# The first projection's z and sums of squares, the gates of the recurrent layer and the joins of the delta rule: other products, other loads

### What is the reference?

```python
# layer 0
proj = x @ w_in                                  # 1024 x 1024 by 1024 x (768 + 1536 + 512 + 8)
aq, ak, av, bqkv, bz, bbeta, ba = split(proj)
q = rope(aq, positions); k = rope(ak, positions) # (x1*cos - x2*sin, x2*cos + x1*sin) per head of 64
qkv = silu(causal_conv(bqkv, conv_w))
bq, bk, bv = split(qkv)
bq = l2norm(bq) * 128 ** -0.5; bk = l2norm(bk)   # x * rsqrt(sum(x * x) + 1e-6), heads of 128
...
t_inv = triangular_solve(eye + lower, eye)       # per head and chunk of 64 frames
...
o = o * rsqrt(mean(o * o) + 1e-6) * norm_g * silu(z)   # z = bz
# layer 1
xg, xr = split(h @ w_in)
xr = causal_conv(xr, conv_w) + conv_b
r = sigmoid(xr @ w_a + b_a); i = sigmoid(xr @ w_x + b_x)   # four blocks of 256 x 256
a = exp(-8 * r * softplus(-lam)); b = sqrt(1 - a * a) * (i * xr)
y = gelu(xg) * scan(a, b)
```

### What was edited?

- z is made by three single-pass products for each full one. The weights are split by ACT and DVE, and x is split quarter by quarter while the narrow tiles run, in place of chunk by chunk after z; the z weights are loaded ahead of the constants.
- The rotary halves are swapped by four transfers within SBUF per chunk, in place of a product with a permutation; the sign moves into the angles' constants.
- The sums of squares are two single-pass products with rounded ones: ACT rounds the squares, DVE takes the low half, and PE waits for it.
- The gates of the recurrent layer become three single-pass products each; ACT and DVE split the branch and the gate weights, pair by pair. The layer's first two weight chunks are loaded during the combination before it, and its idle products go from 5 to 2.
- The joins use blocks of 64 rows and columns in place of 128 with zeros, and the keys for the second join are read in place; C6 and its loads go.

```diff
+        w_z, w_z_lo = m.sb_both("w_z", [P, KC, HALF], scope=scope)
+        w_z_hi = bkq_r[:, 0, :, :].rearrange("p h (a w) -> p (h a) w", w=HALF)
...
+        x_hi_parts = [(slice(0, 5), m.h_r[:, 3:8, :]), (slice(5, KC), x_rest)]
+        x_hi = [m.h_r[:, 3 + c, :] for c in range(5)] + [x_rest[:, c, :] for c in range(3)]
...
+        sq_hi = m.h_r[:, 2, :]
+        sq_lo = w_z_lo[:, 2:6, :].rearrange("p (s a) b -> p s (a b)", s=2)
...
+                def turn_halves(n):
+
+                    sp.wait_ge(evac, 2 * NT + n + 1)
+                    if n >= 2:
+                        sp.wait_ge(fin, n - 1)
+                    for b in range(4):
+                        to, of = SUB * b, SUB * (b ^ 1)
+                        sp.dma_start(sq[to:to + SUB, n % 2, :], raw[of:of + SUB, n % 2, CONV - 1:]).then_inc(s_rot[n % 2], 16)
+
                 for n in range(N_CH):
...
+                    if 2 <= n < N_QK + 2:
+                        turn_halves(n - 2)
...
+                    cols = slice(t * P, (t + 1) * P)
+                    if t % 2 == 0:
+                        if g < NT:
+                            pe.wait_ge(s_x[t // 2], 16)
+                        else:
+                            pe.wait_ge(x_split, t + 2)
...
-                        mm = pe.matmul(ps[:, g % 4, 0:n], hT[:, c, t * P:(t + 1) * P], w[:, c, :],
-                                       start=(c == 0), stop=(c == KC - 1))
+                        if g == NT:
+                            pe.wait_ge(z_split, c + 1)
+                        if g < NT:
+                            mm = pe.matmul(ps[:, g % 4, 0:P + 8], hT[:, c, cols], w_vs[:, c, :], start=(c == 0), stop=(c == KC - 1))
+                        else:
+                            mm = three(pe, ps[:, g % 4, :], (x_hi[c][:, cols], x_lo[:, c, cols]),
+                                       (w_z_hi[:, c, :], w_z_lo[:, c, :]), c == 0, c == KC - 1)
                     mm.then_inc(proj, 1)
...
-                        if n == 0:
-                            pe.wait_ge(x_split, c + 1)
...
+                    if n < 13:
+                        pe.wait_ge(sq_split, n - N_QK + 1)
...
-                        lhs = m.c(C_PERM) if n < N_QK else m.c(C_ONES)
                         for u in range(2):
-                            rhs = (raw[:, n % 2, CONV - 1 + u * HALF:CONV - 1 + (u + 1) * HALF] if n < N_QK
-                                   else sq[:, n % 2, u * HALF:(u + 1) * HALF])
-                            mm = pe.matmul(ps[:, b + u, :], lhs, rhs, start=True, stop=True)
+                            cols = slice(u * HALF, (u + 1) * HALF)
+                            pe.matmul(ps[:, b + u, :], ones[:], sq_hi[:, cols], start=True, stop=False)
+                            mm = pe.matmul(ps[:, b + u, :], ones[:], sq_lo[:, n % 2, cols], start=False, stop=True)
...
-                    if n:
+                    if n > N_QK:
                         after(n - 1)
...
+                    if g < NT and g % 2 == 0:
+                        q = g // 2
+                        cols = slice(2 * q * P, 2 * (q + 1) * P)
+                        act.wait_ge(s_x[q], 16)
+                        for chunks, high in x_hi_parts:
+                            act.activation(high[:, :, cols], hT[:, chunks, cols], ACT.Copy).then_inc(x_taken, 1)
+                    if g == NT - 2:
+                        for c in range(KC):
+                            act.wait_ge(s_wz[c // 4], 16)
+                            act.activation(w_z_hi[:, c, :], w_z[:, c, :], ACT.Copy).then_inc(z_taken, 1)
...
                             act.activation(sq[:, n % 2, :], bkq[:, kq, i, :], ACT.Square).then_inc(silu, 1)
+                            act.wait_ge(silu, n - N_QK + 1)
+                            if n > N_QK:
+                                act.wait_ge(post, n - N_QK)
+                            act.activation(sq_hi, sq[:, n % 2, :], ACT.Copy).then_inc(sq_taken, 1)
...
+                for q in range(4):
+                    cols = slice(2 * q * P, 2 * (q + 1) * P)
+                    v.wait_ge(proj, 2 * q + 2)
+                    for k, (chunks, high) in enumerate(x_hi_parts):
+                        v.wait_ge(x_taken, 2 * q + k + 1)
+                        take_low(v, x_lo[:, chunks, cols], hT[:, chunks, cols], high[:, :, cols]).then_inc(x_split, 1)
+                    if q == 2:
+                        for c in range(KC):
+                            v.wait_ge(z_taken, c + 1)
+                            take_low(v, w_z_lo[:, c, :], w_z[:, c, :], w_z_hi[:, c, :]).then_inc(z_split, 1)
...
-                for c in range(KC):
-                    v.wait_ge(x_taken, c + 1)
-                    take_low(v, x_lo[:, c, :], hT[:, c, :], x_hi[c]).then_inc(x_split, 1)
...
+                    if n < N_QK:
+                        v.wait_ge(s_rot[n % 2], 64 * (n // 2 + 1))
+                    else:
+                        v.wait_ge(post, n - N_QK + 1)
...
-                        steps.link(v.tensor_tensor(halves(tmp), both, halves(sin), ALU.mult))
+                        steps.link(v.tensor_tensor(tmp, sq[:, n % 2, :], sin, ALU.mult))
...
+                    if N_QK <= n < 13:
+                        v.wait_ge(sq_taken, n - N_QK + 1)
+                        take_low(v, sq_lo[:, n % 2, :], sq[:, n % 2, :], sq_hi).then_inc(sq_split, 1)
...
+        BLOCKS_64 = [slice(0, C), slice(C, P)]
+        UPPER, LOWER = BLOCKS_64
+        part = lambda b, rows, hd: ps[rows, b, hd * C:(hd + 1) * C]
+        parts = lambda b, rows: ps[rows, b, 0:H * C].rearrange("p (h w) -> p h w", w=C)
...
                     for hd in range(H):
-                        mm = pe.matmul(head(XB(t), hd), C5[:, j, hd], T[:, j, hd], start=True, stop=True)
+                        for rows in BLOCKS_64:
+                            mm = pe.matmul(part(XB(t), rows, hd), C5[rows, j, hd], T[rows, j, hd], start=True, stop=True)
...
                     for hd in range(H):
-                        pe.matmul(head(XB(t), hd), TT[:, j, hd], X5[:, j, hd], start=True, stop=True)
-                        mm = pe.matmul(head(TB(t), hd), X5[:, j, hd], TT[:, j, hd], start=True, stop=True)
+                        pe.matmul(part(XB(t), UPPER, hd), TT[UPPER, j, hd], X5[UPPER, j, hd], start=True, stop=True)
+                        pe.matmul(part(TB(t), LOWER, hd), X5[LOWER, j, hd], TT[LOWER, j, hd], start=True, stop=True)
+                        mm = pe.matmul(part(TB(t), UPPER, hd), X5[UPPER, j, hd], TT[UPPER, j, hd], start=True, stop=True)
...
-                    pe.wait_ge(s_c6[j], 16 * (t // 2 + 1))
                     for hd in range(H):
-                        mm = pe.matmul(head(XB(t), hd), C6[:, j, hd], T5[:, j, hd], start=True, stop=True)
+                        mm = pe.matmul(part(XB(t), LOWER, hd), bkq[UPPER, 0, hd, t * P + C:(t + 1) * P], T5[UPPER, j, hd],
+                                       start=True, stop=True)
...
                     for hd in range(H):
-                        mm = pe.matmul(head(TB(t), hd), X6[:, j, hd], TT5[:, j, hd], start=True, stop=True)
+                        mm = pe.matmul(part(TB(t), UPPER, hd), X6[LOWER, j, hd], TT5[LOWER, j, hd, C:], start=True, stop=True)
...
-                def scale(t, mm, bank_of, dst, done):
+                def scale(t, mm, rows, dst, done):
                     v.wait_ge(mm, t + 1)
-                    v.tensor_tensor(dst[:, t % 2], bank(bank_of(t)), col(beta[:, t]), ALU.mult).then_inc(done, 1)
+                    by_row = beta[rows, t, :, None].to_broadcast([rows.stop - rows.start, H, C])
+                    v.tensor_tensor(dst[rows, t % 2], parts(XB(t), rows), by_row, ALU.mult).then_inc(done, 1)
 
                 def join_first(t):
                     j = t % 2
                     v.wait_ge(t5_mm, t + 1)
-                    v.tensor_tensor(T5[:, j], T[:, j], bank(XB(t)), ALU.subtract)
-                    v.tensor_tensor(TT5[:, j], TT[:, j], bank(TB(t)), ALU.subtract).then_inc(t5_out, 1)
+                    v.tensor_tensor(T5[UPPER, j], T[UPPER, j], parts(XB(t), UPPER), ALU.subtract)
+                    for rows in BLOCKS_64:
+                        ins = v.tensor_tensor(TT5[rows, j, :, rows], TT[rows, j], parts(TB(t), rows), ALU.subtract)
+                    ins.then_inc(t5_out, 1)
...
-                    v.tensor_tensor(TT5[:, j], TT5[:, j], bank(TB(t)), ALU.subtract).then_inc(t6_out, 1)
+                    v.tensor_scalar(TT5[UPPER, t % 2, :, C:], parts(TB(t), UPPER), -1.0, None, ALU.mult).then_inc(t6_out, 1)
...
+        ax_hi = ln_r[:].rearrange("p s (x k w) -> p s x k w", x=2, k=2)
+        branch = [[gate_r[:, k, :] for k in range(1, 5)], [gate_r[:, k, :] for k in range(4, KC)],
+                  [xr_r[:, 0, :], xr_r[:, 1, :], gate_r[:, 6, :], gate_r[:, 7, :]], [xr_r[:, k, :] for k in range(4)]]
...
-                    pe.wait_ge(conv, 2 * hd + 2)
+                    pe.wait_ge(ax_split, 3 * hd + 3)
+                    out = slice(q * P, (q + 1) * P)
```

(122 more changed lines are left out.)

71 lines of the change are left out of this document (23 added, 48 removed).

### Where does the old version spend its time?

The page is one execution under the profiler, slowest core; times in us unless marked ns, Lnnn a source line. Parts: engine busy times, 40 slices in busy tenths (PEclk is TensorE's granted clock), DMA queues, the critical chain, the costliest instruction groups (busy, mean ns, idle before and its releaser), DMA issues. The chain is left out here.

```text
span 2362.6 us, 29467 instructions
## 1 busy us (share of the span) xinstructions
PE 2204.4 (93%) x10447; PEld 1749.7 (74%) x10447; DVE 1734.5 (73%) x1764; ACT 1383.7 (59%) x1481; POOL 490.6 (21%) x320
## 2 busy tenths in 40 slices
PE   8999966989989999999997899989999999999985
PEld 5677755877868888888883676658778888888862
DVE  3349967564679899899884684563789898898866
ACT  3135445153258878878874527753268878878852
POOL 0000040001113333433420001101123433433422
PEclk9999976999989999999998899999899999999997
DMA  4011110222069999999983230050189999999945
GB/s 154 18 45 38 34 31 23 58 102 117 36 233 376 382 387 385 395 390 389 389 305 154 92 121 29 27 223 38 65 307 387 383 385 395 381 398 387 390 187 235
DMA packets 133803, 524.03 MB, mean 222 GB/s; under 512 B 38336, under 2 KB 42848, under 8 KB 99296
## 3 DMA queue, kind: packets, MB, share of 16 engines
q1 hardware_dynamic: 114720, 489.42, 54.6%
q0 software_dynamic: 19008, 33.60, 3.7%
HBM read 505.39 MB, written 51.92 MB: 236 GB/s over the span
## 5 line engine op out<-in xcount | busy, mean ns | idle before, releaser
L2132 DVE TENSOR_TENSOR w_lo_e<-raw,w_hi_e 128x2048 fp32r<-128x2048 f32 x192 | 439.1, 2291 | 54.5 <-ACT w_hi_e L2081 49.4
L2081 ACT ACTIVATE w_hi_e<-raw 128x2048 fp32r<-128x2048 f32 x192 | 367.8, 1918 | 124.9 <-PE ps L1357 101.7
L1355 PE MATMUL ps<-w_hi_e,x_hi_e 128*128 128x512 f32 x1024 | 407.8, 398 | 7.3 <-DVE w_lo_e L2132 6.0
L1357 PE MATMUL ps<-w_hi_e,x_lo_e 128*128 128x512 f32 x1024 | 401.7, 392 | 0.0
L1356 PE MATMUL ps<-w_lo_e,x_hi_e 128*128 128x512 f32 x1024 | 401.2, 392 | 0.0
L2132 DVE TENSOR_TENSOR w_lo_e<-raw_more_e,w_hi_e 128x2048 fp32r<-128x2048 f32 x128 | 292.7, 2287 | 65.7 <-ACT w_hi_e L2081 63.9
L2081 ACT ACTIVATE w_hi_e<-raw_more_e 128x2048 fp32r<-128x2048 f32 x128 | 245.7, 1919 | 13.9 <-PE ps L1357 13.9
L1992 POOL DMA_INDIRECT expert_rows<-hT,idx_e x64 | 97.0, 1516 | 687.7 <-ACT hT L2095 687.7
L1355 PEld LDWEIGHTS ps<-w_hi_e,x_hi_e 128*128 128x128 f32 x1024 | 194.1, 190 | 46.6 <-issue 6.8
L1357 PEld LDWEIGHTS ps<-w_hi_e,x_lo_e 128*128 128x128 f32 x1024 | 193.7, 189 | 41.7
L1356 PEld LDWEIGHTS ps<-w_lo_e,x_hi_e 128*128 128x128 f32 x1024 | 194.1, 190 | 38.5
(11 more groups left out here) (412 smaller groups left out, 4286.0 us busy)
## 6 DMA issues: line engine op xcount, KB each, us to landing
raw<-in_moe_w_up SPq DMA_DIRECT2D x126, 1024.0 KB, 8.1
raw_more_e<-in_moe_w_down SPq DMA_DIRECT2D x64, 1024.0 KB, 7.8
raw_more_e<-in_moe_w_gate SPq DMA_DIRECT2D x62, 1024.0 KB, 7.2
hT<-in_moe_w_gate SPq DMA_DIRECT2D x62, 1024.0 KB
raw<-in_moe_w_down SPq DMA_DIRECT2D x62, 1024.0 KB, 8.9
y_c<-expert_rows SPq DMA_DIRECT2D x32, 512.0 KB, 10.3
h_rows<-h SPq DMA_DIRECT2D x24, 512.0 KB, 2.6
w_ch<-in_w_ch SPq DMA_DIRECT2D x17, 512.0 KB, 3.5
```

The lines of the kernel that those rows point to most:

```text
L1355: pe.matmul(out, lhs[0], rhs[0], start=start, stop=False)
L1357: return pe.matmul(out, lhs[1], rhs[0], start=False, stop=stop)
L2081: act.activation(w_hi[:, p.split, :], ring[p.raw], ACT.Copy).then_inc(taken, 1)
L2132: v.tensor_tensor(w_lo[:, p.split, :], ring[p.raw], w_hi[:, p.split, :].bitcast(F32), ALU.subtract).then_inc(split, 1)
```

### What were the times without the change?

| what | value |
|---|---|
| device time, median of 3 runs | 2366.34 us (2364.11 to 2366.42) |
| profiled execution: its time, its span | 2364.45 us, 2362.6 us |
| PE busy, share of the span | 2204.4 us, 93% |
| DVE busy | 1734.5 us, 73% |
| ACT busy | 1383.7 us, 59% |
| PE, DVE busy from 0 to 160 us | 149.01, 53.20 us |
| PE, DVE busy from 200 to 300 us | 98.12, 92.52 us |
| PE, DVE busy from 300 to 400 us | 64.15, 75.25 us |
| granted clock of PE, mean of the execution | 0.957 |

### What happened to the run time?

The edit saved 1.4% of the run time.

The changed kernel takes 2332.14 us (median of 4 runs, 2328.93 to 2332.84) where the kernel before, beside it, takes 2365.23 us (2364.04 to 2366.42): a ratio of 0.9857, with a 95% interval of 0.984 to 0.9875. (The ratios here are estimates over the runs and need not equal the quotient of two medians.) The forecast was 2346 us; the gain is 33 us where 20 were forecast, and the time stands on the lower edge of the range.

The account below looks back on a forecast made before the run. z was taken as bound by TensorE, and the projection from the second convolution on as paced by VectorE. Gains of 4 + 8.5 + 2.5 + 5 = 20 us gave 2346 us, range 2332 to 2360.

Parts of the forecast that it names:

- 4 us in the projection: Projection: gain left after z and rotary savings are mostly given back to VectorE's added passes and TensorE's waits, about 4 us.
- 8.5 in the gates: Recurrent layer's gates: 64 full products become triples, 0.17 us less each, 11 us, less 2.5 us for the first split.
- 2.5 for weights loaded ahead: Recurrent layer: weights loaded ahead give 2.5 us.
- 5 for the joins: Joins: 20 products of 128 columns become 28 of 64 per tile, with 5 us of gain expected on the path.
- some 15 us of TensorE work goes, of which I expect 5 on the path: Joins: smaller products remove some 15 us of TensorE work, but only 5 us of it shortens the total.
- 13.1 us for each of five groups of products: Joins: all five groups of products were taken to be like the one shown, 13.1 us.
- 18 to 19 us earlier: Projection: z saves 11 us, rotary chunks 8.6; with a smaller handover wait the first convolution starts some 18 to 19 us earlier.
- 9 us for the passes: Projection: the low half of the squares adds one 1.14 us VectorE pass in eight chunks, 9 us.
- 5 for the last chunks: Projection: TensorE waits for the low half before each sum, so enters the last three chunks with no lead; 5 us charged.
- The price of a product: TensorE: a full-precision product takes 0.86 us; single-pass products start 0.23 us apart, 0.69 us a triple.
- 2.5 us for the first split only: Recurrent layer's gates: splits fit beside TensorE except the first, which costs 2.5 us.
- slower case, 2374 us: Whole kernel: VectorE and ScalarE hold every chunk and gate by 2 us more than products save; slower given 0.07 chance.

### Why was the forecast right in direction and short in size?

The forecast added up 4 us in the projection, 8.5 in the gates, 2.5 for weights loaded ahead and 5 for the joins. In the same places the traces show 5.6, 3.1, 3.9 and 14.3 us, and 5.6 us elsewhere.

**The main cause of the gain is TensorE's time in the joins, and the forecast put two thirds of it off the path.** The delta rule went from 103.5 to 89.2 us. With the old joins alone put back it took 100.8 us, so 11.6 us are the joins'. A steady pair of tiles says the same: 22.13 us before, 19.20 after, 11.7 us over four pairs. With three of the four groups of join products issued twice, and all else small, the stretch took 14.3 us more than in the changed kernel, so it is TensorE's time that counts there. The remaining 2.7 us of the stretch the joins do not explain; with the old joins back, a load of the keys was waited for 0.6 us less than before, and the granted clock after the first 13 us or so was 0.99 in place of 0.96. Why it was higher was not settled.

The step that failed is "some 15 us of TensorE work goes, of which I expect 5 on the path": 11.6 us were on the path. The forecast showed no row on who waits there. The groups of the kernel before over the delta rule, on DVE and on PE (busy, mean ns, then idle time before them and what ended it):

```profile
L1053 DVE TENSOR_TENSOR X<-ps,beta 128x512 f32<-128x512 f32 x16 | 11.0, 690 | 23.9 <-PE ps L959 18.8 <-PE ps L975 5.0
...
L975 PE MATMUL ps<-T,joins 128*128 128x128 f32 x64 | 8.1, 277 | 0.5 <-DVE TT L1059 0.5
```

VectorE stood 23.9 us waiting for join products, TensorE 0.5 us for VectorE's pass between them: the other pair's products and the state's filled TensorE while VectorE worked. So what TensorE saved in a steady pair came off the pair.

The size of 15 us was near by luck. The forecast took 13.1 us for each of five groups of products; the others took 13.0, 9.9, 8.1 and 8.0 us, these busy times overlap, and going from 20 products to 28 of half the width would have taken 19.7 us off its 65.5. Counted from start to start, the joins fell from 8.9 to 5.2 us a pair, 14.8 us in all, of which 0.8 us a pair went back to the larger products beside them.

**The projection was judged rightly.** The forecast said that z and the rotary chunks would let the first convolution start 18 to 19 us earlier (measured 158.69 to 139.39, 19.3 us) and that most of it would be given back, since VectorE, which sets the pace of the normed chunks at 13.48 us each, gets a pass of 1.14 us more in each. The chunk measured 14.62 us, TensorE waited 15.3 us in eight places for the low half of the squares, and the projection ended 5.6 us earlier (forecast 4). Both parts of the loss came: the forecast charged 9 us for the passes and 5 for the last chunks, which TensorE enters with no lead; from the first convolution to the last reciprocal (271.67 us before, 259.60 after) 7.2 us were lost, and from there to the end, 41.2 us in place of 34.7, another 6.5. Its 18 to 19 us do not quite follow from their terms, which add up to 19.6, and z and the rotary chunks were not put back one by one: their 19.3 us are read from the traces. With the old full-precision sums of squares alone put back, the projection ended another 13.4 us earlier and the kernel took 2318.16 us, against 2360.98 before on that chip, a ratio of 0.9807. The cheaper product was worth nothing there; with its split it cost 13 us.

**The price of a product was right.** A full product of 512 columns starts 0.86 us after the last, a single-pass one 0.23 us, so three of these save 0.17 us, as forecast; z took some 44.6 us in place of 55.2. The Trainium skill, in "FP8 and Floating Point Precision", "TensorE Precision Notes", has full FP32 as four passes; this trace agrees in kind, at 3.7 times.

**The gates came out smaller.** The forecast took 11 us off for 64 products at 0.17 us each and allowed 2.5 us for the first split only, 8.5 in all. The splits fit beside TensorE for none of the four pairs: it waited 5.6 us in four places for the low half of the gate weights. The gate stretch fell by 4.4 us (139.4 to 135.0), and the eight chunks ahead of it, in which the first of these waits falls (1.9 us), grew by 1.3: 3.1 us in all. With the old gates alone put back the stretch was 139.4 us again. The 11 us less the waits would be 5.4; where the other 2.3 went is open. The stretch in which the weights are loaded ahead, with three idle products less, fell by 3.9 us, where 2.5 were forecast; no run puts this part back alone.

**Some 5 us came from stretches that no part of the change has been shown to shorten.** The output projection and routing, whose code is the same, took 152.6 us in place of 156.0. Windows of its last part, before, after, and with the old squares put back (granted clock is the third number from the end; cut by time, they hold nearly the same instructions):

```profile
620.00:671.80 51.80, 47.82 (x213) 34.46 (x212) 36.41 (x123) 10.87 (x14) 8.91 (x7) 0.77 0.24 91
```

```profile
600.00:646.70 46.70, 42.70 (x209) 30.75 (x209) 36.20 (x121) 10.81 (x14) 8.51 (x7) 0.85 0.27 99
```

```profile
588.00:639.60 51.60, 47.78 (x212) 34.43 (x212) 36.23 (x122) 10.86 (x14) 8.48 (x7) 0.77 0.24 90
```

The mean granted clock differs, 0.77 or 0.85 of 2.4 GHz, a mixture of time at 1.2 and at 2.4 GHz; PE is busy for over 90% of each window. In the profiled executions of the six kernels the stretch took 151.6, 152.6 and 152.6 us, or 156.0, 158.6 and 158.7, and the values don't go with the joins: with the small joins and the old squares it took 158.6 us, with the doubled joins 151.6. So these 3.4 us go with the granted clock, and no part of the change has been shown to cause it. They need not belong to the kernel at all: the two executions at 158.6 and 158.7 us were the slowest of four of their kernels (2325.64 us beside 2314.17 to 2318.29, and 2351.56 beside 2340.28 to 2345.34), and those at 151.6 us and, with the old gates, at 152.6 us the fastest of theirs. In keys and attention the change only leaves out the fill of one tile and its loads; with these back the stretch was still 103.8 us, and it was 103.7 to 104.9 in all four altered kernels, against 105.9 before. Whether these 1.8 us have the same cause was not settled.

The sum by stretches: 5.6 + 1.8 + 14.3 + 3.4 + 3.9 - 1.3 + 4.4 + 0.4 = 32.5 us, the difference of the two spans (projection, keys and attention, delta rule, output projection and routing, weights ahead, eight chunks, gates, rest).

The forecast's slower case, 2374 us, does not follow from what it names either: 2 us lost in the eight normed chunks and the four pairs of gates alone would be 24 us, 2390 us.

### What carries over to other kernels?

Before a saving is halved for "not on the path", look at which of the two engines waits for the other in that stage: 23.9 us of VectorE waiting for TensorE against 0.5 us the other way pointed to TensorE, and 11.6 us came where 5 had been allowed. A smaller product can also cost its neighbours something, so compare whole periods and not the changed groups alone: 2.9 us a pair here, not 3.7. A cheaper product that needs its operand split first moves work to other engines; where VectorE already runs gapless, the split can cost more than the product saves (here 13 us lost on products that nobody waited for). A small operand split just ahead of its use, as the gate weights here, may be better split earlier: the wait took back half of the 11 us here. An earlier split was not tried.

### What did the runs show of the hardware that was not expected?

Two 64 by 64 products at different halves of the partitions run side by side. The group with 16 products, alternating between upper and lower half, took 1.08 us (439.99 to 441.07), the group with 8 products, all in one half, 1.07 us (427.84 to 428.91): the second half was free. The Trainium skill says so in "TensorE: Matmul & The Clock Gate", "Part 3: Packing small matmuls", where products in different row groups overlap, and this trace agrees, in full precision too. The group with 24 products, 16 of them in one half, took 2.00 us (442.16 to 444.16), about as long as a doubled group with 16 in each half (2.02 us).

Products of 64 by 64 between products of 128 by 128 cost these some time. In a steady pair with four small groups the larger products took 0.8 us more from start to start than in the kernel before, some 0.1 us for each of the eight changes of shape.

The granted clock of a stretch with the same instructions can differ from one profiled execution to another and be worth 3 to 7 us: about 152 us, or 156 to 159 us, in the output projection and routing. Each kernel has one trace, so whether this goes with the kernel or with the execution is open. A gain of this size in a stretch that was not touched is no evidence for a change.
